# A hybrid decoder layer on eight cores: eight own projection units cut into quarters and placed inside the recurrence tiles

### What does this kernel compute?

```python
# x: (1, 1024, 1024) float32
h = rms_norm(x, attn_norm_g)
z = h @ w_in                      # 1024 -> 512 q + 128 k + 128 v + 1792 RWKV columns
A = sliding_window_attention(q, k, v, sinks)      # window 128, 8 heads
zs = zr + (zr_prev - zr) * rwkv_mu                # token shift of the RWKV columns
w_log = -softplus(-(w0 + tanh(xw) @ w2)) - 0.5    # decay, low rank
a = sigmoid(a0 + xa @ a2)
g = sigmoid(xg) @ g2
# per token and head, state S (64 x 64):
#   sa = S @ a_t ;  S = S * w_t + sa b_t' + v_t k_t' ;  y_t = S @ r_t
R = (group_norm(y) + bonus) * g
x = x + concat([A, R]) @ w_out
x = x + relu(rms_norm(x) @ w_up)**2 @ w_down      # d_ff 4096
out = rms_norm(x, final_norm_g)
```

### What was edited?

Of the eleven own units three stay between the full units and the tiles. The other eight (12 to 19) are cut into quarters of 6 matmuls (`p0` to `p3`) which stand in the PE order inside tiles 0 to 5, each behind a named step; their splits and evictions stand inside the tiles in the orders of the other engines. The values' units become the last four full units; full units 5 to 8 are cut into quarters too (`q0` to `q3`), and the first tile is prepared between those. The order of steps inside the tiles and the tail is changed a little on every engine. The ring of raw weights has five buffers of its own and four more that are free only after the full units. The first 16 pieces of the later weights are loaded whole, in one transfer each, and no longer one by one behind the state's steps. The lists of the other engines' heads and tails are left out here.

```diff
-RK0, RV0, RWA = 0, 4, 8
+RK0, RWA, RV0 = 0, 4, 5
...
-RAW = 9
+RAW = 5
+SPARE = 4
 EXTRA = 7
+
+
+
+FIRST = 5
...
+IN_HEAD = 12
+
+
+def unit_buffer(n):
+
+    return n % UNIT_RING if n < N_ALL else (n - N_ALL) % 2
+
+
+def buffer_before(n):
+
+    return n - UNIT_RING if n < N_ALL + 2 else n - 2
...
 PE_HEAD = [
-    ("proj", 9), ("proj", 10), ("lora", 0), ("proj", 11), ("ssq", 0), ("proj", 12), ("proj", 13), ("tr_v", 0),
-    ("proj", 14), ("rx", 0), ("proj", 15), ("proj", 16), ("proj", 17), ("proj", 18), ("lb", 0), ("ln", 0),
-    ("lora", 1), ("proj", 19), ("a0", 0), ("b0", 0), ("ssq", 1), ("lakv", 0), ("a1", 0), ("b1", 0),
-    ("tr_0", 0), ("a2", 0), ("b2", 0), ("rx", 1),
+    ("q0", 5), ("q1", 5), ("q2", 5), ("q3", 5), ("lora", 0), ("q0", 6), ("q1", 6), ("q2", 6), ("ssq", 0),
+    ("q3", 6), ("q0", 7), ("q1", 7), ("rx", 0), ("q2", 7), ("q3", 7), ("q0", 8), ("q1", 8), ("q2", 8),
+    ("q3", 8), ("proj", 9), ("proj", 10), ("tr_v", 0), ("ln", 0), ("lb", 0), ("lora", 1), ("proj", 11),
+    ("a0", 0), ("b0", 0), ("ssq", 1), ("a1", 0), ("b1", 0), ("tr_0", 0), ("b2", 0), ("a2", 0), ("rx", 1),
+    ("lakv", 0),
 ]
 PE_TILE = [
-    ("a3", 0), ("b3", 0), ("tr_1", 0), ("as0", 0), ("b4", 0), ("a4", 0), ("tr_v", 1), ("a5", 0), ("lb", 1),
-    ("u0", 0), ("ln", 1), ("lora", 2), ("bu0", 0), ("b0", 1), ("a0", 1), ("ssq", 2), ("as1", 0), ("b1", 1),
-    ("a1", 1), ("u1", 0), ("rx", 2), ("b2", 1), ("a2", 1), ("lakv", 1), ("bu1", 0), ("tr_0", 1),
+    ("a3", 0), ("b3", 0), ("tr_1", 0), ("b4", 0), ("a4", 0), ("tr_v", 1), ("as0", 0), ("a5", 0), ("lb", 1),
+    ("u0", 0), ("ln", 1), ("bu0", 0), ("lora", 2), ("b0", 1), ("a0", 1), ("ssq", 2), ("as1", 0), ("a1", 1),
+    ("b1", 1), ("u1", 0), ("rx", 2), ("b2", 1), ("a2", 1), ("lakv", 1), ("bu1", 0), ("tr_0", 1),
 ]
...
+PE_FILL = [
+    (("lb", 1), ("p0", 12)), (("lb", 1), ("p1", 12)), (("u0", 0), ("p2", 12)), (("u0", 0), ("p3", 12)),
+    (("lb", 2), ("p0", 13)), (("lb", 2), ("p1", 13)), (("u0", 1), ("p2", 13)), (("ln", 2), ("p3", 13)),
+    (("a5", 2), ("p0", 14)), (("a5", 2), ("p1", 14)), (("u0", 2), ("p2", 14)), (("ln", 3), ("p3", 14)),
+    (("a5", 3), ("p0", 15)), (("a5", 3), ("p1", 15)), (("lb", 4), ("p2", 15)), (("ln", 4), ("p3", 15)),
+    (("b0", 4), ("p0", 16)), (("b0", 4), ("p1", 16)), (("b0", 4), ("p2", 16)), (("b0", 4), ("p3", 16)),
+    (("a5", 4), ("p0", 17)), (("u0", 4), ("p1", 17)), (("ln", 5), ("p2", 17)), (("ln", 5), ("p3", 17)),
+    (("as1", 4), ("p0", 18)), (("as1", 4), ("p1", 18)), (("as1", 4), ("p2", 18)), (("as1", 4), ("p3", 18)),
+    (("lb", 6), ("p0", 19)), (("lb", 6), ("p1", 19)), (("u0", 5), ("p2", 19)), (("u0", 5), ("p3", 19)),
+]
+DVE_FILL = [
+    (("E0", 1), ("ev", 12)), (("ET3", 0), ("lh", 12)), (("G0", 2), ("ev", 13)), (("kk", 2), ("lh", 13)),
+    (("E0", 3), ("ev", 14)), (("t2", 3), ("lh", 14)), (("E0", 4), ("ev", 15)), (("t2", 4), ("lh", 15)),
+    (("ET0", 4), ("ev", 16)), (("ET4", 3), ("lh", 16)), (("G0", 5), ("ev", 17)), (("t2", 5), ("lh", 17)),
+    (("cs", 6), ("ev", 18)), (("E0", 5), ("lh", 18)), (("E0", 6), ("ev", 19)), (("ET2", 5), ("lh", 19)),
+]
+ACT_FILL = [
+    (("ksq", 1), ("hi", 12)), (("Vtok", 1), ("hi", 13)), (("TT", 1), ("hi", 14)), (("U1", 1), ("hi", 15)),
+    (("U1", 2), ("hi", 16)), (("ksq", 5), ("hi", 17)), (("R0", 4), ("hi", 18)), (("aa1", 6), ("hi", 19)),
+]
+POOL_FILL = [
+    (("bt", 1), ("lo", 12)), (("bt", 2), ("lo", 13)), (("pca", 1), ("lo", 14)), (("kka", 4), ("lo", 15)),
+    (("kka", 4), ("lo", 16)), (("pca", 4), ("lo", 17)), (("Sd1", 4), ("lo", 18)), (("kka", 6), ("lo", 19)),
+]
+
+
+def in_order(head, tile_steps, tiles, tail, fill):
+
+    out = []
+    for at in head + [(step, i + t) for i in range(tiles) for step, t in tile_steps] + tail:
+        out += [at] + [step for anchor, step in fill if anchor == at]
+    return out
...
+MAKES["p0"] = [("own", 7)]
...
-SLOTS = [2, 3, 4, 5, 6, 7, 8, 9, 10, 11, 0, 1, 12, 13, 14, 15]
+SLOTS = [5, 6, 7, 8, 0, 1, 2, 3, 4, 9, 10, 11, 12, 13, 14, 15]
...
+        def own_bank(n):
+
+            return ps[5 + n % 2] if n < IN_HEAD else bank("own")
...
                 s = slot_of(q)
                 if q >= N_IN + len(SLOTS):
                     wait_low(sp, q - len(SLOTS))
+                elif s >= RAW + SPARE:
+
+                    sp.wait_ge(dve_read, units_done(N_IN, 2))
                 elif s >= RAW:
 
-                    sp.wait_ge(proj_full, units_done(N_ALL if s < RAW + 3 else N_IN, 2))
+                    sp.wait_ge(z_ok, N_ALL)
                 elif q >= N_IN:
                     wait_low(sp, s + RAW * ((N_IN - 1 - s) // RAW))
                 elif q >= RAW:
                     wait_low(sp, q - RAW)
-                if N_IN <= q < N_IN + len(SLOTS):
-
-                    for i in range(STRIPS):
-                        r = slice(i * P // STRIPS, (i + 1) * P // STRIPS)
-                        sp.dma_start(w_raw[s][r], w_rest[q - N_IN][r]).then_inc(raw_in[s], 16)
-                else:
-                    sp.dma_start(w_raw[s][:], w_units[q] if q < N_IN else w_rest[q - N_IN]).then_inc(raw_in[s], 16)
+                sp.dma_start(w_raw[s][:], w_units[q] if q < N_IN else w_rest[q - N_IN]).then_inc(raw_in[s], 16)
 
             load_w(0)
             for k in range(2):
@@ -625,12 +671,8 @@
                              (lnb_s, ln_b.to_broadcast([P, 512])), (sink_s, sinks.to_broadcast([P, HEADS])),
                              (far_s, far.to_broadcast([P, 1]))):
                 sp.dma_start(dst[:], src).then_inc(consts_in, 16)
-            for q in range(3, N_IN + SOON):
+            for q in range(3, N_IN + len(SLOTS)):
                 load_w(q)
-
-            for i in range(len(SLOTS) - SOON):
-                sp.wait_ge(done["state"], i + 1)
-                load_w(N_IN + SOON + i)
...
+            def own_quarter(i):
+
+                def products(n):
+                    u_ = unit_buffer(n)
+                    if i == 0:
+                        pe.wait_ge(wu_hi_ok, n + 1)
+                        wait_low(pe, n)
+                        wait_bank(pe, "own", n)
+                    for k in range(i * KT // 4, (i + 1) * KT // 4):
+                        for s, (w, a) in enumerate(((wu_hi, h_hi), (wu_hi, h_lo), (wu_lo, h_hi))):
+                            o = M(bank("own")[:, 0:2 * P], w[u_][:, k, :], a[:, TILES // 2 - 1, k, :],
+                                  start=k == 0 and s == 0, stop=k == KT - 1 and s == 2, skip_group_check=True)
+                    if i == 3:
+                        o.then_inc(filled("own"), 1)
+                return products
...
-            for n in range(3, N_ALL):
+            for n in range(3, FIRST):
                 unit(n)
+
+            def full_quarter(i):
+
+                def products(n):
+                    u_ = unit_buffer(n)
+                    if i == 0:
+                        pe.wait_ge(wu_hi_ok, n + 1)
+                        wait_low(pe, n)
+                        pe.wait_ge(dve_read, units_done(n - 1, 2))
+                    for k in range(i * KT // 4, (i + 1) * KT // 4):
+                        for s, (w, a) in enumerate(((wu_hi, h_hi), (wu_hi, h_lo), (wu_lo, h_hi))):
+                            last = k == KT - 1 and s == 2
+                            for h in range(2):
+                                o = M(unit_bank(n, h)[:], w[u_][:, k, :], a[:, 2 * h:2 * h + 2, k, :],
+                                      start=k == 0 and s == 0, stop=last, skip_group_check=True)
+                                if last:
+                                    o.then_inc(proj_full, 1)
+                return products
```

More of the change, by code:

```diff
@@ L91 @@
     ("a3", 6), ("tr_1", 6), ("b3", 6), ("tr_v", 7), ("as0", 6), ("b4", 6), ("a4", 6), ("sc0", 7), ("lb", 7),
[6 rows of a table removed]
[6 rows of a table added]
 ]
 DVE_HEAD = [
[5 rows of a table removed]
[4 rows of a table added]
 ]
 DVE_TILE = [
-    ("ET3", 0), ("at", 1), ("ET4", 0), ("kt", 1), ("E0", 1), ("G0", 1), ("xw0", 2), ("aa0", 2), ("st0", 0),
-    ("ET0", 1), ("ssm", 2), ("xw2", 2), ("cs", 2), ("ET1", 1), ("dm", 2), ("t2", 2), ("kk", 2), ("k2", 2),
-    ("ET2", 1), ("st1", 0),
+    ("ET3", 0), ("k2", 1), ("ET4", 0), ("kt", 1), ("at", 1), ("E0", 1), ("G0", 1), ("st0", 0), ("xw0", 2),
+    ("ET0", 1), ("ssm", 2), ("aa0", 2), ("xw2", 2), ("cs", 2), ("ET1", 1), ("dm", 2), ("kk", 2), ("ET2", 1),
+    ("st1", 0), ("t2", 2),
 ]
@@ L134 @@
 ACT_TAIL = [
[8 rows of a table removed]
[8 rows of a table added]
 ]
 POOL_HEAD = [
[3 rows of a table removed]
+    ("lo", 6), ("kx", 0), ("lo", 7), ("rn", 0), ("dp", 0), ("aa2", 0), ("pcb", 0), ("lo", 8), ("lo", 9),
+    ("zero", 0), ("lo", 10), ("kka", 0), ("bt", 0), ("lo", 11), ("kx", 1), ("rn", 1),
 ]
 POOL_TILE = [
-    ("bt", 1), ("kx", 2), ("pca", 0), ("pcb", 1), ("Sd0", 0), ("Sd1", 0), ("rn", 2), ("aa2", 2), ("dp", 2),
-    ("kka", 2),
+    ("aa2", 1), ("dp", 1), ("kka", 1), ("bt", 1), ("pca", 0), ("kx", 2), ("pcb", 1), ("Sd0", 0), ("Sd1", 0),
+    ("rn", 2),
 ]
@@ L154 @@
 POOL_TAIL = [
```

(137 more changed lines are left out.)

### What did one profiled run look like?

The page is one execution under the profiler, slowest core; times in us unless marked ns, Lnnn a source line. Parts: engine busy times, 40 slices in busy tenths (PEclk is TensorE's granted clock), DMA queues, the critical chain, the costliest instruction groups (busy, mean ns, idle before and its releaser), DMA issues. The chain is left out here.

```text
span 442.5 us, 14881 instructions; the slowest of 8 cores (437.8 to 442.5 us)
## 1 busy us (share of the span) xinstructions
PE 415.8 (94%) x6426; PEld 355.9 (80%) x6426; DVE 325.9 (74%) x501; ACT 244.3 (55%) x410; POOL 163.5 (37%) x182
## 2 busy tenths in 40 slices
PE   5999999999998999999999999999998999999993
PEld 5688888888997888878888888888887788888882
DVE  0991955554489668877869687786679899999993
ACT  3961000000046356767766667758535888787871
POOL 2845887322266635556455354630310000000000
PEclk9699999999999999999999999999999999999997
DMA  7978202111131000312121121213316999999901
GB/s 195 320 255 283 90 0 96 49 47 49 47 100 44 3 3 5 81 40 82 46 59 53 50 58 51 80 47 116 98 49 228 269 311 349 340 324 315 362 24 47
DMA packets 17841, 56.04 MB, mean 127 GB/s; under 512 B 3952, under 2 KB 3952, under 8 KB 17776
## 3 DMA queue, kind: packets, MB, share of 16 engines
q1 hardware_dynamic: 17776, 55.09, 39.3%
HBM read 54.56 MB, written 0.52 MB: 124 GB/s over the span
## 5 line engine op out<-in xcount | busy, mean ns | idle before, releaser
L1243 DVE TENSOR_TENSOR w_lo<-w_raw,w_hi 128x1024 fp32r<-128x1024 f32 x72 | 86.2, 1232 | 4.2 <-ACT w_hi L655 1.3
L655 ACT ACTIVATE w_hi<-w_raw 128x1024 fp32r<-128x1024 f32 x72 | 75.1, 1060 | 14.3 <-PE bank L1950 8.8
L655 ACT ACTIVATE wu_hi<-w_raw 128x1024 fp32r<-128x1024 f32 x20 | 20.8, 1053 | 78.7 <-PE bank L1579 58.9
L956 POOL TENSOR_TENSOR wu_lo<-w_raw,wu_hi 128x512 fp32r<-128x512 f32 (+1 forms) x20 | 43.1, 2159 | 56.8 <-ACT wu_hi L655 56.6
L655 ACT ACTIVATE GX<-bank 128x512 f32<-128x512 f32 (+1 forms) x80 | 39.8, 549 | 14.0 <-PE bank L1632 13.8
L1019 POOL TENSOR_TENSOR ss<-ss,neg_half 128x1 f32<-128x1 f32 (+1 forms) x3 | 2.8, 926 | 110.1 <-DVE ss L1534 92.1
L1243 DVE TENSOR_TENSOR ET<-bank,level 128x256 f32<-128x256 f32 x80 | 29.9, 414 | 13.8 <-PE bank L1632 13.6
L1632 PE MATMUL bank<-ET,GX 64*64 64x64 f32 x1280 | 31.8, 222 | 3.7 <-ACT GX L655 2.0
L1197 DVE TENSOR_TENSOR z_tmp<-bank,rs1b 128x512 f32<-128x512 f32 x17 | 11.0, 687 | 31.5 <-PE bank L1579 31.4
L1632 PEld LDWEIGHTS bank<-ET,GX 64*64 64x64 f32 x1280 | 27.5, 134 | 8.1 <-ACT GX L655 7.1
L1632 PE MATMUL bank<-GX,ET 64*64 64x128 f32 (+1 forms) x1024 | 32.0, 259 | 1.1 <-DVE ET L1243 0.8
(11 more groups left out here) (252 smaller groups left out, 1053.2 us busy)
## 6 DMA issues: line engine op xcount, KB each, us to landing
w_raw<-in_w_rest SPq DMA_DIRECT2D x56, 512.0 KB, 9.3
w_raw<-in_w_units SPq DMA_DIRECT2D x20, 512.0 KB, 10.0
w_raw<-in_w_rest SPq DMA_DIRECT2D x128, 64.0 KB, 2.3
xs<-in_x_t SPq DMA_DIRECT2D x8, 512.0 KB, 11.4
x<-in_x_own SPq DMA_DIRECT2D x1, 512.0 KB, 3.6
gf_s<-in_g_final SPq DMA_DIRECT2D x1, 512.0 KB, 7.5
out<-y_out SPq DMA_DIRECT2D x2, 256.0 KB, 2.2
w2a_s<-in_w2a SPq DMA_DIRECT2D x1, 256.0 KB, 15.6
```

The costliest lines, as they stand in the source:

```text
L655: return nc.scalar.activation(o, i, f, **kw)
L956: G.tensor_tensor(flat(wu_lo[n % UNIT_RING][:])[:, c], w_raw[n % RAW][:, c], flat(wu_hi[n % UNIT_RING][:])[:, c].bitcast(F32), ALU.subtrac ...
L1243: return V.tensor_tensor(o, a, b, op)
```

### How long did it take before?

| what | value |
|---|---|
| time, median of 3 runs | 443.55 us (443.42 to 444.52) |
| the profiled execution's own time | 444.35 us |
| its span (slowest of 8 cores, 437.8 to 442.5) | 442.5 us |
| TensorE busy | 415.8 us (94%) |
| VectorE busy | 325.9 us (74%) |
| ScalarE busy | 244.3 us (55%) |
| GpSimd busy | 163.5 us (37%) |
| granted TensorE clock, mean of the slowest core | 0.987 |
| HBM read | 54.56 MB |
| loads of the first 16 pieces of the later weights | 128 of 64 KB each |
| other weight loads | 76 of 512 KB each |

### What happened to the run time?

Run time went up by 3.4%.

The changed kernel takes 458.69 us (458.23 to 459.69, four runs); the kernel before took 443.93 beside it. The ratio is 1.0335 (1.0312 to 1.0358): 14.8 us slower, where 433 us was forecast. The profiled execution took 458.82 us, its span is 457.0 us.

A forecast was written before the change was run, and what follows sets the result against it. Between full units and MLP, TensorE's own order of steps was held to bound the kernel. 443.5 less 11 for filled holes and 1 for the head gave 431.5; new waits made it 433 us, range 427 to 442.

The forecast's parts named there:

- the whole loads: Later weights' 512 KB loads, each in one transfer: said to stay ahead of their use and change the time by nothing.
- The step on the holes: Six tiles: quarters of own units were to fill about half of 22.8 us of TensorE holes, 11 us.
- The added 12 us: Six tiles: matmul latency shown as busy, some ten stops a tile at 0.2 us, 2 us a tile.
- The price on the other engines: Inside tiles: new waits, each unit bringing 1.05 us to ACT and 2.2 to POOL; they moved 431.5 to 433 us.
- A unit costs 2.87 us and eight cost 23.0: Head: a unit of 24 matmuls, 0.12 us apart, takes 2.87 us; moving eight takes 23.0 us off.
- the 1 us that the prediction counted besides: Own units' stretch, 2.7 us idle: 1 us won with eight units gone and tile 0 prepared beside full units.
- The prediction's way to a slower end: Tiles: splits and evictions precede the solver's evictions, quarters don't hide, ACT delays the chain; about 451 us, slower given 0.09.

### Why was the prediction wrong?

The prediction was 433 us; the kernel took 458.69, 14.8 us more than before. Two of its steps failed. It put the whole loads at nothing, and their bursts cost 10.2 us: that is the main cause of the slower time. And it let the quarters fill 11 us of holes in the tiles, and about 1 us was filled: with the loads paced again the kernel still took 448.45 us and not 433, so the forecast would have missed without the loads too.

**The main cause is the bursts of loads, counted as nothing.** The prediction held that the whole 512 KB loads stay ahead of their use and so cost nothing. They are ahead of their use, but they cost 10.2 of the 14.8 us: with the loads put back into strips of 64 KB, released one by one by the steps of the state, the changed kernel took 448.45 us and not 458.69. Releasing them one by one but whole gave 449.99, so it is the burst that hurts (8.7 us) and much less the size of a transfer (1.5). The reverse trial agrees: the kernel before, with whole loads and no pacing as its only change, took 449.37 us against 443.95.

How a load that nobody waits for costs time is seen in the trace. From about 194 to 201 us the DMA engines are busy throughout (up to 377 GB/s). No packet of an instruction queue starts between 191.0 and 198.2 us, where elsewhere in the tiles one comes every 3 to 8 us, and TensorE stands 3.22 us in the middle of a group of like matmuls, with no semaphore to wait for. It is late code that stops it: in the seven kernels' traces there are 82 such stops of 0.7 us or more between 110 and 340 us, and every one stands 187 or 188 of TensorE's records past a multiple of 256. In the changed kernel TensorE goes on 2.2 to 3.1 us after a packet of code started. Such stops are no more than 1.2 us in the kernel before, and reach 3.5 us behind the bursts (4.0 in the kernel before with its loads unpaced). That it is the loads that make the code late is shown by the load trials; the code's own path was not changed. The Trainium skill ("Runtime: NRT & Kernel Launch", section "Instruction fetch mechanics") says that the sequencer streams code in 16 KiB blocks over a DMA queue of its own, and that crossing a block is "mostly hidden". This trace has packets of 16 KB on an instruction queue of their own; "mostly hidden" agrees with the kernel before, with 0.2 to 2.7 us of such waits a core, and does not with the changed one, with 4.4 to 9.0.

Another part of this cost is the clock. After the stop the granted clock is 0.50 (1.2 GHz) from 202 to 204 us. Core 4, with two falls of 3.4 us behind bursts and one ahead of the tiles, ended at 457.0 us; core 2, at full clock throughout the tiles, at 450.4. Not all of that is the clock, as core 4's longest stop was longer too (3.22 us against 1.87). By an estimate from these rows, 6.8 us at half speed cost 3.4 us at most. The time is that of the slowest core.

**The step on the holes missed in kind.** The prediction counted 10.8 us of idle time in six tiles, added 12 us of latency that shows as busy, and let the quarters fill 11 of 22.8. TensorE's idle time in the tiles was 9.7 us before and 9.0 with the quarters in and the loads paced: hardly any was filled. With five of each quarter's six matmuls left out, 18.3 of their 19.2 us came back, so about 1 us of that was hidden, or 2.1 by the tiles of one core alone. The added 12 us had no row behind it but a guess of ten stops a tile. The idle time is short stops for products of VectorE and ScalarE, and most quarters stand at other places, in dense stretches of the order. One thing narrows the choice: a unit's four quarters add up in bank 7, which six steps of a tile also use, so they must stand between two of these. Whether quarters set right ahead of the waiting steps would hide was not tried.

**The price on the other engines was seen, and undersized.** The prediction allowed 1.5 us for the splits and evictions inside the tiles, and named ScalarE's and GpSimd's but not the half of each low part that VectorE computes. Eight units cost 27.7 us in the tiles against 23.0 of matmuls at their issue rate. With most matmuls cut away 6.8 us remained beside the 3.8 of those left, and one such split by VectorE, 1.77 us long and ahead of a solver's eviction, turns a wait of 0.36 us into 1.61. The 6.8 us as a whole were not taken apart.

**What held.** A unit costs 2.87 us and eight cost 23.0: the head fell from 51.0 to 26.4 us in the kernel with paced loads. As the full units end 2.1 us later there, the tiles start 22.5 us earlier, and the 1 us that the prediction counted besides was not won. The new orders of steps were not counted and are worth 4.0 us: six tiles without units take 114.5 and not 118.5 us.

The remaining 4.5 us, with the loads paced, read from core 5 (spans 441.2 and 444.0 us): the full units end 2.1 us later, the head is 24.6 shorter, the tiles 23.7 longer, the tail 1.9 longer, the pieces 0.6 shorter. The slowest cores, 446.9 and 442.5 us, are further apart; that of the paced kernel had 3.4 us at half clock from 128.3 us, in the head, behind no burst of these loads. Why the clock falls there, on some cores of the changed kernel and of its variants, stays open. The tail's 1.9 us, with its own new order of steps, was not taken apart.

The prediction's way to a slower end, that quarters don't hide and splits hold up the solver, describes the tiles as they turned out. Its 451 us left the loads out, as the forecast did; that it comes near the 448.45 us with paced loads is partly luck, as it counted ScalarE's splits (8.4 us) and not the new orders (4.0 us won).

### What carries over to other kernels?

A load that is early enough is not free: release bulk loads one by one by the progress of a dense, unrolled stretch, since its own code is loaded meanwhile, here 16 KB every 3 to 8 us. A stop with no semaphore in the middle of like matmuls is a sign of it: see whether such stops stand a fixed count of instructions apart. To move work into holes, list the waits that end last and set each piece just ahead of one; the sum of idle and latency over a stage is no capacity. A small trial tells the rest: leave out most of the moved matmuls and see how much time comes back.

### What did the runs show of the hardware that was not expected?

TensorE can stop for code: in the seven kernels' traces all 82 of its stops of 0.7 us or more without a semaphore (all cores, 110 to 340 us) stand a whole multiple of 256 of its instructions apart, to within one. A burst of loads that nobody waits for makes these stops longer: 3.22 us on the slowest core, with 190 to 377 GB/s on the DMA engines, against 1.2 us at most before. VectorE's idle time in the same burst, 6.84 us, is its wait for TensorE's products, though the profile puts it down to issue.

In the first burst four cores stopped for 2.4 to 3.5 us and their granted clock was 0.50 for 3.4 to 6.8 us from then on; four with stops of 1.3 us or less kept 1.00. The length of the stop alone doesn't decide it: at the second burst a core fell with a stop of 1.7 us, and one with 2.5 us did not. So bursts also spread the cores: 447.6 to 457.0 us, against 441.6 to 446.9 once the loads were paced.
